# Differential heads: the product with V in pieces of two key blocks, and PSUM banks divided by use

**Trace summary.** One profiled execution on the slowest core, in us unless ns is written; L12 is line 12 of the kernel. 1 busy time (PEld: TensorE's weight loads), 2 busy tenths in 40 slices (PEclk: granted clock), 3 DMA queues, 4 the chain that ended last, 5 costly groups with the idle time before them and its releaser, 6 DMA issues.

```text
span 3368.5 us, 37553 instructions
## 1 busy us (share of the span) xinstructions
PE 3162.1 (94%) x14298; PEld 2462.5 (73%) x14298; DVE 1818.4 (54%) x3028; ACT 979.1 (29%) x1890; POOL 931.9 (28%) x613
## 2 busy tenths in 40 slices
PE   7999999988889999989999999999989999898788
PEld 3567878665558887878888788887867887566567
DVE  1499994278874447761432544344234616766761
ACT  2331010267761114560001200000213311656650
POOL 0123223000002325654332432332323434401012
PEclk9899999999999999999999999999999999999889
DMA  8012233200002111112323111112211211000012
GB/s 213 19 43 67 72 107 100 100 7 20 20 19 57 46 36 41 40 52 81 119 95 118 63 50 50 45 49 72 85 64 57 83 45 34 8 1 7 1 51 93
DMA packets 189465, 196.42 MB, mean 58 GB/s; under 512 B 12657, under 2 KB 152429, under 8 KB 188525
## 3 DMA queue, kind: packets, MB, share of 16 engines
q1 hardware_dynamic: 174269, 142.08, 14.7%
q10 hardware_dynamic: 15024, 51.98, 4.1%
HBM read 153.15 MB, written 40.89 MB: 58 GB/s over the span
## 4 chain that ended last, share of the span: by engine, by line
PE 69%; issue 10%; DVE 9%; ACT 5%; POOL 3%; POOLq 1%; DVEq 1%; DMA 1%; ACTq 1%; SPq 0%
PE psum L679 66%; PE psum L683 3%; POOL rounded L1343 2%; ACT arena L1515 2%; DVE arena L1999 2%; DVE arena L2161 2%; DVE arena L1996 1%; DVE rounded L1996 1%; POOLq L1342 1%; POOL stat L1332 1%; DVE arena L2638 1%; ACT arena L1658 1%; ACT arena L1964 1%; DVE arena L2149 1%; DMA z_d<-arena 0%
## 5 line engine op out<-in xcount | busy, mean ns | idle before, releaser
L679 PE MATMUL psum<-rounded,rounded 128*128 128x512 f32 (+2 forms) x9664 | 2262.4, 392 | 64.4 <-DVE rounded L1996 25.0
L679 PEld LDWEIGHTS psum<-rounded,rounded 128*128 128x128 f32 x9664 | 1819.4, 190 | 466.9 <-issue 70.9
L679 PE MATMUL psum<-arena 128*128 128x512 f32 (+11 forms) x2514 | 717.7, 441 | 50.0 <-ACT arena L1515 27.2
L1341 POOL CAST rounded<-arena 128x1024 fp32r<-128x1024 f32 (+1 forms) x190 | 208.4, 1097 | 1533.9 <-DMA arena<-in_w_in 750.3
L679 PEld LDWEIGHTS psum<-arena 128*128 128x128 f32 (+3 forms) x2514 | 388.4, 194 | 262.3 <-issue 197.0
L1515 ACT ACTIVATE arena<-psum 128x512 f32<-128x512 f32 (+9 forms) x564 | 305.4, 569 | 839.2 <-PE psum L679 700.0
L1343 POOL TENSOR_TENSOR rounded<-arena,rounded 128x1024 fp32r<-128x1024 f32 (+1 forms) x190 | 467.0, 2458 | 28.2 <-issue 1.3
L683 PE MATMUL psum<-ident,arena 128*128 128x128 f32 (+1 forms) x1784 | 267.7, 289 | 77.2 <-ACT arena L1515 23.6
L683 PEld LDWEIGHTS psum<-ident,arena 128*128 128x128 f32 (+1 forms) x1784 | 221.1, 148 | 144.0 <-issue 47.2
L1996 DVE TENSOR_TENSOR rounded<-arena,rounded 128x1024 fp32r<-128x1024 f32 (+3 forms) x164 | 221.5, 1381 | 164.2 <-ACT rounded L1518 162.7
L1996 DVE TENSOR_TENSOR arena<-arena,psum 128x512 f32<-128x512 f32 (+1 forms) x144 | 105.6, 745 | 364.2 <-PE psum L679 336.5
(11 more groups left out here) (167 smaller groups left out, 1536.0 us busy)
## 6 DMA issues: line engine op xcount, KB each, us to landing
arena<-in_w_in SPq DMA_DIRECT2D x84, 512.0 KB, 3.8
arena<-in_w_ffn_up SPq DMA_DIRECT2D x44, 512.0 KB, 3.8
arena<-in_w_ffn_down SPq DMA_DIRECT2D x22, 512.0 KB, 3.6
z_d<-arena ACTq DMA_DIRECT2D x32, 256.0 KB, 3.1
gate_d<-arena ACTq DMA_DIRECT2D x16, 512.0 KB, 4.0
arena<-in_w_ssm_out SPq DMA_DIRECT2D x16, 512.0 KB, 4.3
arena<-z_d SPq DMA_DIRECT2D x32, 256.0 KB, 3.0
arena<-gate_d ACTq DMA_DIRECT2D x16, 512.0 KB, 3.4
```

Source lines behind the costliest of these rows:

```text
L679: return pe.matmul(out, lhsT, rhs, start=start, stop=stop)
L1341: pool.tensor_copy(high_part, raw)
```

**Starting point.**

| what | before |
|---|---|
| median of 3 runs (lowest, highest) | 3378.52 us (3374.95, 3381.63) |
| the profiled execution | 3370.18 us |
| its span | 3368.5 us |
| TensorE matmul busy | 3162.1 us (94%) |
| VectorE busy | 1818.4 us (54%) |
| ScalarE busy | 979.1 us (29%) |
| mean granted TensorE clock | 0.976 |

**Reference program.**

```python
y_mla = mla_branch(...)    # 8 heads, queries and keys of 96, values of 64, causal
y_diff = diff_branch(...)  # 4 heads, two maps of 32 each, values of 64, causal
y_mem = mem_branch(...)    # 4 heads of 64, against 256 memory tokens
x = x + (concat([y_mla, y_diff, y_mem]) * silu(z)) @ w_out

# a differential head, for 128 queries:
sc = einsum("bqhmd,bkhmd->bhmqk", q, k) * scale      # m = 0, 1: two maps
p = softmax(where(causal, sc, -inf))
o = einsum("bhqk,bkhd->bqhd", p[:, :, 0] - lam * p[:, :, 1], v)
o = rms_norm(o, subln_g) * (1 - lam_init)
```

**Patch.** For differential heads 0 to 2, a sweep's product with V is issued two key blocks a step, over 2 steps (4 blocks) or 4 steps (8 blocks), accumulating in one bank; the last differential head, the latent heads and the memory heads keep the whole sweep in one step. VectorE copies the sum in the step after the last piece. In the differential and the memory heads, scores rotate over banks 0 to 3, transposes (also of the maps and of the subsequent norm) over 4 to 6, and the sums use bank 7; the latent heads keep all 8 banks. The norm of the first pair of differential heads comes three steps later.

```diff
-        summed_at = {n + PV_LAG: n for n in sweeps2}
-        STEPS2 = len(subs2) + PV_LAG + 2
+        pieces_at, summed_at = {}, {}
+        for n in sweeps2:
+            nk = 2 if subs2[n]["ph"] == "e" else subs2[n]["nk"]
+            cut = subs2[n]["ph"] == "d" and subs2[n]["h"] < DH // 2 - 1
+            cuts = range(0, nk, 2) if cut else (0,)
+            for m, b in enumerate(cuts):
+                pieces_at.setdefault(n + PV_LAG + m, []).append((n, range(b, b + 2 if cut else nk), nk))
+            summed_at.setdefault(n + PV_LAG + len(cuts) - 1, []).append(n)
+
+        def ring_of(ph, ring):
+
+            return ALL if ph == "m" else ring
...
-                    out = bank(name, 1 if u["nk"] <= 4 else 2)
+                    out = bank(name, 1 if u["nk"] <= 4 else 2, ring_of(u["ph"], FOR_SCORES))
...
-                        four(("T", N1 + n, grp), [probs[:, b * P:(b + 1) * P] for b in spots])
-                if s in summed_at:
-                    n = summed_at[s]
+                        four(("T", N1 + n, grp), [probs[:, b * P:(b + 1) * P] for b in spots], ring_of(u["ph"], FOR_TURNED))
+                for n, blocks, nk in pieces_at.get(s, ()):
...
-                    pe.wait_ge(*written(("T", N1 + n, last_group(u))))
-                    out = bank(name)
-                    pe.wait_ge(*vacated(name))
-                    keys = 2 if u["ph"] == "e" else u["nk"]
-                    for b in range(keys):
+                    if blocks[0] == 0:
+                        pe.wait_ge(*written(("T", N1 + n, last_group(u))))
+                        bank(name, 1, ring_of(u["ph"], FOR_SUMS))
+                        pe.wait_ge(*vacated(name))
+                    out = psum_of(name)
+                    for b in blocks:
                         lo = max(0, b - first) * P if u["ph"] != "e" else 0
-                        last = mm(out[:, lo:512], u["v"](b), pT[:, b, lo:512], b == 0, b == keys - 1)
-                    last.then_inc(full(name), 1)
+                        last = mm(out[:, lo:512], u["v"](b), pT[:, b, lo:512], b == 0, b == nk - 1)
+                    if blocks[-1] == nk - 1:
+                        last.then_inc(full(name), 1)
...
-                    four(("map", h, n), [x[:, (4 * (n % 2) + m) * P:(4 * (n % 2) + m + 1) * P] for m in range(4)])
+                    four(("map", h, n), [x[:, (4 * (n % 2) + m) * P:(4 * (n % 2) + m + 1) * P] for m in range(4)],
+                         FOR_TURNED if s >= N_MLA else ALL)
```

More of the change, by code:

```diff
@@ L650, in hybrid_two_blocks @@
         turned_at = {n + T_LAG: n for n in blocks2}
-        summed_at = {n + PV_LAG: n for n in sweeps2}
-        STEPS2 = len(subs2) + PV_LAG + 2
+        pieces_at, summed_at = {}, {}
[8 more added lines that the diff above has]
+            return ALL if ph == "m" else ring
         halved_at = {N_MLA + 16 * (h - 1) + 2 * p: (h, p) for h in range(DH // 2) for p in range(4)}
         mapped_at = {N_MLA + 16 * (h - 1) + 4 + n: (h, n) for h in range(DH // 2) for n in range(8)}
-        pair_end = {j: max(n for n in sweeps2 if subs2[n]["ph"] == "d" and subs2[n]["h"] == 2 * j + 1) + PV_LAG + 1
+        pair_end = {j: max(n for n in sweeps2 if subs2[n]["ph"] == "d" and subs2[n]["h"] == 2 * j + 1) + PV_LAG + (1 if j else 4)
                     for j in range(2)}
         y2_at = {N_MLA + 65 + 2 * k: k for k in range(5)}
+        STEPS2 = pair_end[1] + 10
         def last_group(u):
@@ L1231, in _ @@
                         pe.wait_ge(sub_squared, j + 1)
-                        out = bank(("ss", j))
+                        out = bank(("ss", j), 1, FOR_TURNED)
                         pe.wait_ge(*vacated(("ss", j)))
@@ L1239, in _ @@
                         for half in range(2):
-                            four(("sr", j, half), [rs_wide[:, 4 * half + n, :] for n in range(4)])
+                            four(("sr", j, half), [rs_wide[:, 4 * half + n, :] for n in range(4)], FOR_TURNED)
             end_phase(pe)
@@ L2614, in _ @@
                         stt(p, p, second_share, p0, ALU.mult, ALU.add).then_inc(probs_ready, 1)
-                if s - 1 in summed_at:
-                    u = subs2[summed_at[s - 1]]
+                for n in summed_at.get(s - 1, ()):
+                    u = subs2[n]
                     name, h = sweep_of(u), u["h"]
```

**Predicted.** The prediction took the differential heads' round trip between engines to set the pace, VectorE nearest the limit. About 3 us for each of three long sweeps plus 1 us made 10 us: 3378.5 - 10 gives 3368.5 us, between 3359 and 3381.

**Outcome.** About level: a run takes 0.42% more time than it did.

The kernel became slower: 3391.05 us, the median of 14 runs (3384.09 to 3397.2), against 3377.49 us of 14 runs of the kernel before beside them. The ratio is 1.0042, with a 95% interval of 1.0032 to 1.0051: about 14 us. One of the 14 runs before took 5356.23 us, far above all others, and is left out of the ratio.

A forecast was written before the change was run, and what follows sets the result against it.

The forecast's parts named there:

- long sweeps starve VectorE: Differential heads: during a sweep's 5.75 us of matmuls no scores arrive, and VectorE stands idle for 2.75 us.
- about 3 us for each of three long sweeps: Differential heads: the time expected back from cutting each of three 8-block sweeps into pieces over four steps.
- the sum's last term: Differential heads: 1 us expected back in all from cutting the short sweeps and dividing the banks.
- scores would no longer wait for copied maps: Differential heads: divided banks let scores go ahead; such waits hold TensorE for 8.6 us, little of it reaching VectorE.
- The rival: Memory heads: two score tiles and one sum bank tie TensorE to ScalarE, 40 us becoming 63; slower had chance 0.09.
- a lesser risk: A lower granted clock might slow the kernel; it was 0.73 already in the last differential heads; no size given.

**Why the prediction was wrong.**

**The main cause.** The prediction was 10 us faster; the kernel is 14 us slower (ratio 1.0042, 1.0032 to 1.0051). The division of the PSUM banks costs more than the cut sweeps give, and the largest single part of that cost is the one bank for the memory heads' sums. With only that undone, the sums of the memory heads rotating over the four score banks that are free by then, the kernel took 3377.44 us, 1.0010 of the kernel before. With the division alone and no sweep cut it took 3400.41 us, 1.0077. With the sweeps cut, only the sums set apart, and all eight banks shared again from the first memory score, it took 3370.99 us, 0.9992 (0.9983 to 1.0001).

**That long sweeps starve VectorE was right.** The 5.75 us of matmuls became four pieces of 1.88, 1.88, 1.67 and 0.87 us with scores between them, and VectorE's 10.9 us of waits for the sums went. The differential heads took 121.7 us instead of 126.5 in the one profile of each, though the same instructions took up to 127.6 us in another kernel.

**The size, about 3 us for each of three long sweeps, was about twice too large.** With the sweeps cut, only the sums set apart, and the eight banks shared from the first memory score on, the differential heads took 122.0 us against 126.5, so about 4.5 us for all, and the whole kernel gained 6 us at most by the interval of its ratio (0.9983). Waits that one row puts at 10.9 us are not time that comes back in full: after the change VectorE waits more often for scores instead (9.8 us against 6.7). Beside divided banks the cut gives 11 to 12 us (1.0077 against 1.0042), but that repairs what the division does.

**The step that failed was the sum's last term, "1 us in all for the short sweeps and the banks".** It took the division as a small gain, since scores would no longer wait for copied maps, and gave 8.6 us as the size of that wait. That row is of the transposes: theirs hardly fell (7.6 us). The scores' own wait was 5.1 us, and it did go. Against it no term stood for what the division takes away: with eight banks in one turn, a bank that one kind of tile did not need went to another. The division alone cost about 25 us. Three places lost it:

- Behind the last exponential (39.6 us instead of 25.8). The sums of the memory heads come one a step, and each needs the only sum bank. One of them waited 4.09 us for VectorE's evacuation of the sum before it, TensorE fell to half clock (granted clock 0.51), and four groups of its work took 5.7 us more; the last three sums no longer ran back to back. With these sums in four banks this stretch took 27.4 us. Giving only the transposes more banks left the wait (5.30 us there) and regained 5 us of the 14.
- In the memory heads' scores (41.2 us instead of 37.4). With two score tiles instead of a share of eight banks, TensorE waits 1.92 us for ScalarE after the second unit, not after the fifth, and the rows of half clock begin that much earlier. When the eight banks were shared from the first memory score on, this stretch took 37.9 us. Scores and transposes sharing seven banks were not enough (42.4 us); why was not worked out.
- In the differential heads, 7.7 us without the cut (134.2 instead of 126.5). Here the trace names several waits and no run sets them apart; the late start of one latent sweep, 2.85 us, is among them, but taking it away showed no measurable gain.

**The rival named the right banks, and was given 0.09.** The prediction's way to a slower kernel was that two score tiles and one sum bank tie TensorE to ScalarE in the memory heads: 23 us if nothing overlapped, and about 3391 us in all. The memory heads did lose, 17.6 us (3.8 + 13.8). That the kernel took 3391.05 us is luck: the loss was smaller than 23 us and the gain of the cut smaller than 10, and the two errors cancel. The engine was another one, too, where most was lost: TensorE waited for VectorE's evacuation of the sum (4.09 us), and for ScalarE's exponentials 1.92 us. What was missed as well is where it would bite: not on average over the 40 us of these heads, but mostly at one long instruction. VectorE's normalization, ahead of that evacuation, took 3.12 us instead of 1.22 while GpSimd split a weight tile beside it. With the sums in four banks it took 3.13 us and TensorE did not wait, so it is the single bank that turned it into a loss. How much the single bank costs without that long instruction was not tried.

**The clock was called a lesser risk, as a cause of its own.** Behind the last exponential it fell as a consequence of a wait for a bank: it was at half rate after the 4.09 us wait (granted clock 0.51), and in the kernel with the memory heads' sums spread over four banks, which lacks that wait, it stayed at full rate through the same instructions (1.00; 1.88 us a sum). In the Trainium skill, "TensorE: Matmul & The Clock Gate", section "A second HAM failure mode: psum-queue depth-cycling", a kernel whose cycling through PSUM banks leaves short gaps on TensorE is reported to swing between the two clock levels. The traces here agree in part: there are the two levels, with sums of 1.88 us at one and 3.75 us at the other, but what stood ahead of this fall was a single wait of 4.09 us, not many short gaps.

**What to carry to other kernels.**

Dividing a shared ring of buffers by use buys independence and pays with slack: count the tiles of each kind in flight at every stage the division lasts through, above all where the mix of kinds changes, as in the tail of a pipeline. If a split product needs a bank of its own, set that bank apart only for the steps that hold it open. A wait on an engine that is not full may still be expensive if the engine's clock falls behind it, so add to an expected wait what the following matmuls cost at the lower clock.

**What had not been expected of the hardware.**

The half clock can last beyond the wait that it follows. In the memory heads TensorE was busy almost without a gap, with scores on 64 rows (3.78 us a unit) and transposes (1.97 us), and stayed at half clock for unit after unit (granted clock 0.50 from 3227.7 to 3246.9 us of after), in every kernel of this study; the clock was full again, with 1.99 us for a unit, only after the last differential sweep of 128 rows. What of that sweep brought it back was not tried. Nor does a wait decide alone: behind the same 2.85 us of waiting, the same latent sweep ran at full clock in after (5.83 us) and partly at half clock in the kernel whose banks are shared again at the end (8.83 us).

VectorE and GpSimd hold each other up. A multiplication of 128x1024 took 3.12 us on VectorE instead of 1.22, and a GpSimd subtraction of 128x1024 beside it 3.23 us instead of 2.35 (timeline of after, both engines):

```profile
3262.54 3.23 POOL L1357 TENSOR_TENSOR rounded<-arena,rounded 128x1024 fp32r<-128x1024 f32 x1
```

```profile
3262.34 1.22 DVE L2010 TENSOR_TENSOR rounded<-arena,rounded 128x1024 fp32r<-128x1024 f32 x1 [3.50 <-ACT rounded L1532]
...
3263.73 3.12 DVE L2010 TENSOR_TENSOR arena<-arena,stat 128x1024 f32<-128x1024 f32 x1
3266.78 0.67 DVE L2010 TENSOR_TENSOR arena<-psum,arena 64x512 f32<-64x512 f32 x1
```

The same engines before:

```profile
3251.12 2.35 POOL L1343 TENSOR_TENSOR rounded<-arena,rounded 128x1024 fp32r<-128x1024 f32 x1
```

```profile
3251.65 2.91 DVE L1996 TENSOR_TENSOR rounded<-arena,rounded 128x1024 fp32r<-128x1024 f32 x1 [3.50 <-ACT rounded L1518]
```

It looks as if they took turns, and the one that began first was not held up. VectorE's instruction of 3262.34 began ahead of GpSimd's and took its 1.22 us; GpSimd's, begun ahead of VectorE's at 3251.12, took its 2.35 us. Both lengthened instructions of VectorE ended 1.1 us after GpSimd's, about the time that they take alone (spans on GpSimd are rough).

The last row of VectorE in after is the evacuation that TensorE waited for. The Trainium skill, "GPSIMD Engine Reference", section "Specifications", says that GpSimd shares its SBUF interfaces with VectorE and contends with VectorE instructions that have two inputs in SBUF. This multiplication has two, and the trace agrees, with the 3.12 us.
